# Moving the third layer's modulation weights from the experts to the second layer's mixers in a four-layer kernel

## The chip, the cores and the metric

One Trainium2 chip, one core of it. The metric is the device time of one execution in microseconds (us), the median of several runs. Lower is better.

## The reference

Four layers act on x of 256 tokens by 1024 features, all in float32: "first0" (a dense feed-forward), "first1" (eight experts, each token goes to two), "even" and "odd". Each layer first turns its conditioning vector into six modulation vectors; the third and fourth layers have a conditioning vector of their own, c_2.

```python
# layers 1 and 2 (first0, first1); layers 3 and 4 have the same form with c_2, ada_w_2
cond = silu(c)                                   # 1 x 1024
for layer in range(2):
    mod = cond @ w_ada[layer] + b_ada[layer]     # 1024 x 6144 weights
    shift_m, scale_m, gate_m, shift_f, scale_f, gate_f = split(mod, 6)
    h = rms_norm(x, norm_mix_g[layer]) * (1 + scale_m) + shift_m
    parts = split(h @ w_in[layer])               # the projection
    mixed = concat(four mixers of parts) @ w_out[layer]
    x = x + gate_m * mixed
    h = rms_norm(x, norm_ffn_g[layer]) * (1 + scale_f) + shift_f
    y = swiglu(h, ...) if layer == 0 else moe_swiglu(h, ...)   # 8 experts, top 2
    x = x + gate_f * y
x = rms_norm(x, final_norm_g)
cs = silu(c_2)
for i in range(2):                               # layers 3 (even) and 4 (odd)
    mod = cs @ ada_w_2[i] + ada_b_2[i]
    ...
```

## The kernel before

All weights lie in HBM as one stream of 1 MB slots (128 partitions x 2048 float32). SyncE loads them in order into a ring of six slots in SBUF, each slot when TensorE has released the slot six places ahead of it. A slot of a projection or of w_out is one product of 256 columns on TensorE; an expert has 14 chunks of 3 slots. The 6144 modulation values of a layer take 24 slots, and VectorE does them: each slot is two multiply-and-sum instructions with the conditioning row (`dot`). The first layer's 24 are 8 loaded ahead of all else and 16 in the ring between its own projection's slots; VectorE does these 16 at set places of its mixer work (`later_part`). For the third layer ScalarE loads three slots in each of the eight experts into a buffer of their own, and VectorE does them there; the second and fourth layers' are done likewise in the feed-forward of the layer ahead of them.

Of the kernel before, what the change touches and what calls it, by code (L numbers as in the profile page):

```python
# [13 lines left out]
D = 1024  # L14
KD = D // P
# [8 lines left out]
MOD_GROUP = 3  # L24
MOD_LATER = MOD_SLOTS - KD
D_FF = 2816
# [48 lines left out]


def stream_plan(plan):

    at, place = 0, {}

    def put(name, n):
        nonlocal at
        place[name] = at
        at += n
    for n, kind in enumerate(plan):
        if kind.startswith("first"):
            put(f"in{n}", 12)
        elif kind == "even":
            put(f"in{n}", GDN_QKV + GDN_Z + GDN_POOL)
        else:  # L90
            put(f"in{n}", ATT_HEADS // 2 * ATT_GROUPS * 3)
        if n == 0:
            put("mod_rest", MOD_LATER)
        put(f"out{n}", D // COLS)
        put(f"ffn{n}", 3 * (MOE_CHUNKS if kind == "first1" else DENSE_CHUNKS))
    place["end"] = at

    for n in range(len(plan)):
        put(f"mod{n}", MOD_SLOTS if n else KD)
    place["all"] = at  # L100
    return place


FIRST_ORDER = [int(i) if i.isdigit() else i for i in "0 1 m 2 m m 3 m 4 m m 5 m 6 m m 7 m m 8 m m 9 m m 10 m 11".split()]
FIRST_AT = [FIRST_ORDER.index(s) for s in range(12)]
LATER_AT = [i for i, s in enumerate(FIRST_ORDER) if s == "m"]
FIRST_SLOTS = len(FIRST_ORDER)
assert len(LATER_AT) == MOD_LATER

# [48 lines left out]
def build_program(nc, x_in, cond_in, params_in, consts_in, stream_in, out, plan=PLAN):  # L158
# [6 lines left out]
    with ExitStack() as ctx:  # L165
# [342 lines left out]
        def parts_before(m):  # L508

            return m * MOD_SLOTS  # L510

        def mod_ready(n):

            return mod_lead.at("m", n) if n else mod_rest.at("m", 0)
# [22 lines left out]
        EXPERT_ROUNDS = EXPERT_SLOTS // RING  # L537

        MOD_LOADS, MOD_SUMS = (1, 4, 7), (4, 7, 10)

# [36 lines left out]
        def _(sp):  # L577
# [22 lines left out]

            def load_first():

                for n in range(FIRST_SLOTS + RING):
                    if n >= RING:
                        before = FIRST_ORDER[n - RING]
                        if before == "m":
                            sp.wait_ge(mod_part, KD + LATER_AT.index(n - RING) + 1)
                        else:
                            sp.wait_ge(weights_used, before + 1)
                    sp.dma_start(ring[:, n % RING, :], stream_in[n]).then_inc(weights_here[n % RING], 16)  # L610

            if "first1" in plan:
                moe_end = moe_first + 3 * MOE_CHUNKS
                load_first()
                load(FIRST_SLOTS + RING, moe_end)
                with sp.If(more_tokens(sp)):

                    sp.wait_ge(weights_used, moe_end)
                    for n in range(RING):
                        sp.dma_start(ring[:, (moe_first + n) % RING, :], stream_in[moe_first + n])\  # L620
                          .then_inc(again_here[(moe_first + n) % RING], 16)
                    with sp.Fori(1, 3 * MOE_CHUNKS // RING) as i:
                        for r in range(RING):
                            sp.wait_ge(passes[1]["used"], (i - 1) * RING + r + 1)
                            sp.dma_start(ring[:, (moe_first + r) % RING, :],
                                         stream_in[bass.ds(i * RING + (moe_first + r), 1)]
                                         .rearrange("a p n -> p (a n)"))\
                              .then_inc(again_here[(moe_first + r) % RING], 16)
                    sp.wait_ge(passes[1]["used"], 3 * MOE_CHUNKS)
                load(moe_end, total_slots)  # L630
            else:
                load_first()
                load(FIRST_SLOTS + RING, total_slots)
            sp.wait_ge(*x_ready(len(norms)))
# [87 lines left out]
        def _(act):  # L722
# [50 lines left out]

            def load_condition():

                act.dma_start(later_cond, cond_in[1]).then_inc(cond_here, 16)

            def condition():

                act.wait_ge(cond_here, 16 * (cond_act.count + 1))  # L780
                act.activation(later_cond, later_cond, ACT.Silu).then_inc(*cond_act.step("cond"))

# [84 lines left out]
            def experts(r):  # L867
                m, base, next_layer = passes[r], (moe_first, 0)[r], plan.index("first1") + 1

# [31 lines left out]
                def visit(e):  # L901
                    def step(i, u, c):
                        g = e * EXPERT_CHUNKS + i * 2 + u
                        if isinstance(e, int) and e == 0 and r == 0 and c in (0, 2):
                            (load_condition if c == 0 else condition)()
                        if c in MOD_LOADS and r == 0 and next_layer < len(plan):
                            load_modulation(next_layer, e, [MOD_LOADS.index(c)])
                        two_on = not (isinstance(e, int) and e == EXPERTS - 1 and c in (EXPERT_CHUNKS - 2, EXPERT_CHUNKS - 1))
# [156 lines left out]
            def feed_forward(n, kind):  # L1065
# [19 lines left out]
                def visit(c, odd):  # L1085
                    final = isinstance(c, int) and c == DENSE_CHUNKS - 1
                    if plan[n] == "even" and isinstance(c, int) and c < 2:
                        (load_condition if c == 0 else condition)()
                    if n + 1 < len(plan) and not isinstance(c, int):
# [6 lines left out]
                    if not (isinstance(c, int) and c == 0) and not final:  # L1096
                        high(c, odd, 1)

                def tiles(c, odd):
# [35 lines left out]
        def _(pe):  # L1135
# [22 lines left out]
            def project(n, slots, token_major=(), places=4):  # L1158
                for s in slots:
                    if s >= places:  # L1160
                        pe.wait_ge(*proj_act.at("p", proj_before[n] + s - places))
                    product(place[f"in{n}"] + s if n else FIRST_AT[s], bank(s % places), hT, s in token_major)

# [340 lines left out]
            def out_product(n):  # L1504
                for s in range(4):
                    if n == 0 and s == 0:
                        pe.wait_ge(mod_part, KD + MOD_LATER)
                    product(place[f"out{n}"] + s, bank(s), yT, used=1 + MOD_LATER if n == 0 and s == 0 else 1)

# [224 lines left out]
        def _(dve):  # L1734
# [23 lines left out]
            def mod_parts(m, group, blocks):  # L1758

                row = cond[:, :] if plan[m].startswith("first") else later_cond  # L1760
                if not plan[m].startswith("first"):
                    dve.wait_ge(*cond_act.at("cond", m - 1))
                for b in blocks:
                    dve.wait_ge(mod_here[b], group * 16 + 16 * (KD * (m - 1) + 1))
                    dot(mod_ring[:, b, :], row,
                        lambda h: mod[:, bass.ds(group * (2 * MOD_GROUP) + (m * MODS + 2 * b + h), 1)])

            def later_part(l, count=1):

                if l:  # L1770
                    return
                for _ in range(count):
                    j = later_done[0]
                    later_done[0] += 1
                    at, a = LATER_AT[j], 2 * (KD + j)
                    dve.wait_ge(weights_here[at % RING], 16 * (at // RING + 1))
                    dot(ring[:, at % RING, :], cond[:, :], lambda h: mod[:, a + h:a + h + 1])

            later_done = [0]

# [281 lines left out]
            def experts(r):  # L2062
                m, next_layer = passes[r], plan.index("first1") + 1
                gate = mod_columns(plan.index("first1"), 5)
# [47 lines left out]
                def visit(e):  # L2112
                    def step(i, u, c):
# [11 lines left out]
                        if not is_last(e, c):  # L2125
                            low_down(3 * u + (5 if is_last(e, c + 1 if isinstance(c, int) else 0) else 7), g + 1)
                        if c in MOD_SUMS and r == 0 and next_layer < len(plan):
                            mod_parts(next_layer, e, [MOD_SUMS.index(c)])
                        if c in (0, 1) and not is_first(e):
# [180 lines left out]
            def out_update(n):  # L2310
                g = mod_columns(n, 2)
                dve.wait_ge(*mod_ready(n))
                for s in range(4):
                    dve.wait_ge(weights_used, place[f"out{n}"] + s + 1)
                    for t in range(2):
# [112 lines left out]
def lay_stream(a, plan):  # L2428
# [3 lines left out]
    def put(at, slots):  # L2432
        stream[at:at + len(slots)] = slots
    mods = {"first0": ("w_ada", 0), "first1": ("w_ada", 1), "even": ("ada_w_2", 0), "odd": ("ada_w_2", 1)}
    at_mod = [np.asarray(a[mods[k][0]][mods[k][1]]) for k in plan]
    first = row_slots(at_mod[0].T)
    put(place["mod0"], first[0:KD])
    for slot, to in zip(first[KD:], LATER_AT):
        stream[to] = slot
    for n, kind in enumerate(plan):  # L2440
        if n:
            put(place[f"mod{n}"], row_slots(at_mod[n].T))
        at = place[f"in{n}"]
        layer = 1 if kind in ("first1", "odd") else 0
        if kind.startswith("first"):
            w = a["w_in"][layer]
            for s in range(12):
                put(at + s if n else FIRST_AT[s], column_slots(w, COLUMN_OF[s], COLUMN_OF[s] + COLS))
            put(place[f"out{n}"], column_slots(a["w_out"][layer]))
        elif kind == "even":  # L2450
# [100 lines left out]
```

## Time and profile before

| | before |
|---|---|
| median of three runs | 2709.8 us (2706.08 to 2712.67) |
| the profiled execution | 2710.72 us, span 2708.9 us |
| TensorE busy | 2536.1 us (94%) |
| VectorE busy | 1638.8 us (60%) |
| ScalarE busy | 1123.6 us (41%) |
| DMA | 656.15 MB, mean 242 GB/s |

The span is the time on the chip that the profiler recorded for one execution; busy times are per engine and overlap. In the span the first layer's mixers run from about 40 us, the second layer's from about 418 us, the second layer's out product from 545.69 to 573.55 us, and the experts from about 600 to 1650 us. In the rows, DVE is VectorE, PE is TensorE with PEld its weight loads, ACT is ScalarE; x is a count of instructions, and PEclk is the granted clock of TensorE as a share of full speed.

### The profile page before, as it was taken

What the parts mean: (1) busy time and instruction counts of PE and PEld (TensorE: products, weight loads), DVE (VectorE), ACT (ScalarE), POOL (GpSimd) and SP (SyncE); (2) the same over time, 40 slices, a digit from 0 to 9 for tenths busy, and PEclk for the clock granted to TensorE, in tenths of its full rate; (3) what the DMA queues carried; (4) which work ended last, traced back from release to release, by engine and by line L of the source; (5) the groups of instructions that cost most, each with busy time, mean ns of one, the idle gap of its engine ahead of it and who ended that gap; (6) DMA issues with size and microseconds to landing.
All of it is one profiled execution on the core that took longest, in us unless ns stands there. A gap on an engine that the chain in (4) does not pass through costs nothing.

```text
span 2708.9 us, 36565 instructions
## 1 busy us (share of the span) xinstructions
PE 2536.1 (94%) x13796; PEld 2125.5 (78%) x13796; DVE 1638.8 (60%) x1948; ACT 1123.6 (41%) x1387; POOL 331.0 (12%) x99
## 2 busy tenths in 40 slices
PE   5999999989999999999999997967999899988999
PEld 3879997877777777777777775856899788886998
DVE  5832764337777777777777775343289777761222
ACT  3213113126656565565555564212321446642221
POOL 0005440000000000000000000010445100000543
PEclk8989999889999999999999998988999999998999
DMA  8745873229999999999999995300578434331442
GB/s 345 301 153 226 331 297 124 78 80 380 352 369 348 369 344 375 343 373 344 373 340 373 340 373 187 123 33 1 192 291 325 177 140 140 130 120 62 171 171 93
DMA packets 90382, 656.15 MB, mean 242 GB/s; under 512 B 10032, under 2 KB 10288, under 8 KB 10800
## 3 DMA queue, kind: packets, MB, share of 16 engines
q1 hardware_dynamic: 77472, 564.17, 55.2%
q10 hardware_dynamic: 12816, 90.68, 8.3%
q8 instruction: 65, 1.06, 0.2%
q14 instruction: 29, 0.24, 0.0%
HBM read 653.76 MB, written 1.05 MB: 242 GB/s over the span
## 4 chain that ended last, share of the span: by engine, by line
PE 68%; issue 19%; POOL 6%; DMA 3%; DVE 2%; ACT 2%; ACTq 0%; POOLq 0%; DVEq 0%; SPq 0%
PE bank L1137 67%; POOL ring_rounded L706 5%; DMA ring<-stream_dram 2%; DMA consts<-consts_dram 1%; PE bank L1596 1%; DVE rstd L1795 0%; DVE work L1748 0%; ACT ff_mid L1044 0%; DVE xT L1742 0%; ACT ff_silu L1043 0%; ACT cond_rounded L892 0%; ACT work_rounded L747 0%; PE bank L1463 0%; DVE work L1742 0%; DVE work L2288 0%
## 5 line engine op out<-in xcount | busy, mean ns | idle before, releaser
L1137 PE MATMUL bank<-proj_rounded 128*128 128x512 f32 (+1 forms) x1376 | 442.7, 361 | 0.0
L1137 PE MATMUL bank<-ring_rounded,proj_rounded 128*128 128x512 f32 x896 | 351.2, 392 | 0.0
L1736 DVE TENSOR_TENSOR ring_rounded<-ring,hT_rounded 128x2048 fp32r<-128x2048 f32 x112 | 256.8, 2292 | 144.1 <-ACT hT_rounded L883 144.0
L1137 PE MATMUL bank<-hT_rounded,proj_rounded 128*128 128x512 f32 x896 | 338.8, 439 | 3.7 <-DVE proj_rounded L1736 2.0
L1137 PEld LDWEIGHTS bank<-proj_rounded 128*128 128x128 f32 x1376 | 260.4, 189 | 33.6
L1137 PE MATMUL bank<-yT_rounded,ring_rounded 128*128 128x256 f32 x960 | 271.6, 283 | 0.0
L1137 PE MATMUL bank<-hT,ring 128*128 128x256 f32 x1088 | 256.0, 398 | 10.4 <-ACT hT L771 10.4
L1736 DVE TENSOR_TENSOR ring_rounded<-ring,proj_rounded 128x2048 fp32r<-128x2048 f32 x112 | 256.6, 2291 | 2.0 <-ACT proj_rounded L883 0.4
L1137 PEld LDWEIGHTS bank<-hT,ring 128*128 128x128 f32 x1088 | 217.3, 201 | 49.9 <-issue 18.0
L1137 PE MATMUL bank<-ff_hid,ring 128*128 128x256 f32 x1056 | 232.9, 379 | 0.0
L1137 PEld LDWEIGHTS bank<-hT_rounded,proj_rounded 128*128 128x128 f32 x896 | 169.4, 189 | 64.5 <-issue 23.7
L1137 PEld LDWEIGHTS bank<-ff_hid,ring 128*128 128x128 f32 x1056 | 198.4, 190 | 25.9
L883 ACT ACTIVATE hT_rounded<-ring 128x2048 fp32r<-128x2048 f32 x112 | 215.1, 1920 | 6.6 <-PE bank L1137 5.6
L883 ACT ACTIVATE proj_rounded<-ring 128x2048 fp32r<-128x2048 f32 x112 | 213.6, 1907 | 1.2 <-PE bank L1137 0.8
L1137 PE MATMUL bank<-ring,ff_hid 128*128 128x512 f32 x448 | 210.2, 591 | 0.0
L1137 PEld LDWEIGHTS bank<-ring_rounded,proj_rounded 128*128 128x128 f32 x896 | 169.4, 189 | 50.3 <-issue 19.6
L1137 PEld LDWEIGHTS bank<-yT_rounded,ring_rounded 128*128 128x128 f32 x960 | 184.1, 192 | 0.0
L1748 DVE SCALAR_TENSOR_TENSOR work<-work 128x1024 f32<-128x1024 f32 x96 | 166.3, 1779 | 1.8 <-DMA work<-stream_dram 1.8
L892 ACT ACTIVATE cond_rounded<-ring 128x1024 fp32r<-128x1024 f32 x112 | 119.1, 1063 | 108.1 <-PE bank L1137 94.8
L1137 PE MATMUL bank<-cond_rounded,ff_hid_rounded 128*128 128x512 f32 x448 | 158.6, 395 | 4.4 <-DVE ff_hid_rounded L1736 4.4
L706 POOL TENSOR_TENSOR ring_rounded<-ring,proj_rounded 128x2048 fp32r<-128x2048 f32 x30 | 144.3, 4818 | 137.5 <-ACT proj_rounded L1079 137.5
L673 POOL COPY ff_hid<-proj 128x4 f32<-128x4 f32 (+1 forms) x2 | 0.4, 192 | 1309.1 <-ACT proj L794 1309.0
(287 smaller groups left out, 4669.0 us busy)
## 6 DMA issues: line engine op xcount, KB each, us to landing
ring<-stream_dram SPq DMA_DIRECT2D x537, 1024.0 KB, 5.4
work<-stream_dram ACTq DMA_DIRECT2D x80, 1024.0 KB, 9.0
params<-params_dram ACTq DMA_DIRECT2D x1, 1728.5 KB, 28.5
consts<-consts_dram ACTq DMA_DIRECT2D x1, 1568.0 KB, 37.4
xT<-x_dram ACTq DMA_DIRECT2D x1, 1024.0 KB, 10.0
work<-cond_dram ACTq DMA_DIRECT2D x2, 512.0 KB, 5.3
out_dram<-xT SPq DMA_DIRECT2D x1, 1024.0 KB, 3.9
consts<-consts_dram ACTq DMA_DIRECT2D x1, 577.0 KB, 31.9
```

The source lines that it names most:

```text
L673: pool.tensor_copy(d[:, j:4, 0:lag], src[:, j:4, 0:lag])
L706: pool.tensor_tensor(ring_r[:, at, :], ring[:, at, :], f32(w_high[r]), ALU.subtract)\
L883: act.activation(up_high[half], ring[:, (moe_first + s + half) % RING, :], ACT.Copy)\
L892: act.activation(down_high[:, :], ring[:, (moe_first + s) % RING, 0:D], ACT.Copy)\
L1137: return pe.matmul(o, lhsT=a, rhs=b, start=start, stop=stop, skip_group_check=True)
L1596: last = pe.transpose(bank(4 + u, j * P, j * P + P), ff_mid[:, u, j * P:j * P + P], const("ident"))
L1736: return dve.tensor_tensor(o, a, b, op)
L1748: last = dve.scalar_tensor_tensor(half, half, 1.0, row, ALU.mult, ALU.mult, accum_out=column(h))
```

## The change

The third layer's 24 modulation slots go into the ring of the second layer: 16 between its projection's slots, as in the first layer, and 8 between its four out slots. VectorE does the 16 at the same places of its mixer work, and the 8 in `out_update`: four ahead of the first out slot's update, two ahead of the second, two ahead of the third. TensorE's last out product waits until all 24 are done, since its release counts for them too. The loads and products in the experts go. Silu of c_2 is taken at the end of the first layer's feed-forward, in the row that held silu of c.

```diff
+FIRST_PE = 12 + D // COLS
+SLOT_ORDER = {
+    "first0": slot_order("0 1 m 2 m m 3 m 4 m m 5 m 6 m m 7 m m 8 m m 9 m m 10 m 11 12 13 14 15"),
+    "first1": slot_order("0 1 m 2 m m 3 m 4 m m 5 m 6 m m 7 m m 8 m m 9 m m 10 m 11 "
+                         "m m m m 12 m m 13 m m 14 15"),
+}
+MOD_IN = {"first0": (0, KD), "first1": (2, 0)}
...
+            def load_mixers(n):
+                kind, start = plan[n], place[f"in{n}"]
+                order, (m, part) = SLOT_ORDER[kind], MOD_IN[kind]
+                for i in range(len(order) + RING):
+                    at, before = start + i, i - RING
+                    if before < 0:
+                        if at >= RING:
+                            sp.wait_ge(weights_used, at - RING + 1)
+                    elif order[before] == "m":
+                        sp.wait_ge(mod_part, parts_before(m) + part + MOD_AT[kind].index(before) + 1)
+                    else:
+                        sp.wait_ge(weights_used, start + order[before] + 1)
+                    sp.dma_start(ring[:, at % RING, :], stream_in[at]).then_inc(weights_here[at % RING], 16)
...
 # ScalarE, experts: the loads go; end of the first feed-forward: silu of c_2
-                        if isinstance(e, int) and e == 0 and r == 0 and c in (0, 2):
-                            (load_condition if c == 0 else condition)()
-                        if c in MOD_LOADS and r == 0 and next_layer < len(plan):
-                            load_modulation(next_layer, e, [MOD_LOADS.index(c)])
+                    if n == 0 and final:
+                        act.wait_ge(mod_part, parts_before(2))
+                        load_condition(cond[:, :])
...
 # TensorE, out_product
-                    if n == 0 and s == 0:
-                        pe.wait_ge(mod_part, KD + MOD_LATER)
-                    product(place[f"out{n}"] + s, bank(s), yT, used=1 + MOD_LATER if n == 0 and s == 0 else 1)
+                    used = 1
+                    if plan[n].startswith("first") and s == 3:
+                        used += len(MOD_AT[plan[n]])
+                        pe.wait_ge(mod_part, parts_before(3 if n else 1))
+                    product(slot_at(n, 12 + s) if plan[n].startswith("first") else place[f"out{n}"] + s, bank(s), yT,
+                            used=used)
...
 # VectorE: later_part now works in both first layers; experts and out_update
+                n, (m, part) = firsts[l], MOD_IN[plan[firsts[l]]]
                 if l:
-                    return
+                    dve.wait_ge(*cond_act.at("cond", 1))
                 for _ in range(count):
-                    j = later_done[0]
-                    later_done[0] += 1
-                    at, a = LATER_AT[j], 2 * (KD + j)
+                    j = later_done[l]
+                    later_done[l] += 1
+                    at, a = place[f"in{n}"] + MOD_AT[plan[n]][j], m * MODS + 2 * (part + j)
...
-                        if c in MOD_SUMS and r == 0 and next_layer < len(plan):
-                            mod_parts(next_layer, e, [MOD_SUMS.index(c)])
...
                 for s in range(4):
-                    dve.wait_ge(weights_used, place[f"out{n}"] + s + 1)
+                    if plan[n] == "first1":
+                        later_part(1, (4, 2, 2, 0)[s])
+                    dve.wait_ge(weights_used, out_released(n, s))
```

## Rows read from the trace of the kernel before

**Rows 1.** Windows, busy time of each engine: one expert.
```profile
core 0: us, PE busy (x) PEld busy (x) DVE busy (x) ACT busy (x) POOL busy (x), PEclk, DMA share, GB/s
...
725.00:857.00 132.00, 132.00 (x558) 98.97 (x557) 100.60 (x96) 79.24 (x89) 0.00 (x0) 1.00 0.94 358
```

**Rows 2.** Windows again: first layer's mixers (two stretches), then the second layer's.
```profile
70.00:130.00 60.00, 59.80 (x438) 49.29 (x437) 53.34 (x122) 13.50 (x24) 3.72 (x3) 0.97 0.81 322
130.00:165.00 35.00, 35.00 (x223) 29.93 (x221) 20.13 (x26) 4.27 (x6) 0.00 (x0) 0.80 0.41 150
...
450.00:480.00 30.00, 29.94 (x189) 24.88 (x191) 12.01 (x28) 9.27 (x18) 2.04 (x2) 1.00 0.40 141
480.00:545.00 65.00, 64.09 (x472) 53.38 (x470) 25.92 (x60) 9.09 (x13) 0.00 (x0) 0.87 0.18 65
```

**Rows 3.** Costliest groups (count, busy, mean ns), then VectorE's timeline at the out product.
```profile
L1748 DVE SCALAR_TENSOR_TENSOR work<-work 128x1024 f32<-128x1024 f32 x96 | 166.3, 1779 | 1.8 <-DMA work<-stream_dram 1.8
...
544.90 0.69 DVE L1736 TENSOR_TENSOR yT<-work,proj 128x512 f32<-128x512 f32 x1 [2.04 <-ACT proj L794]
573.60 0.87 DVE L1742 SCALAR_TENSOR_TENSOR xT<-bank,mod,xT 128x256 f32<-128x256 f32 x2 [6.03 <-PE bank L1137]
```

More of the change, by code:

```diff
@@ L24 @@
 MOD_GROUP = 3
-MOD_LATER = MOD_SLOTS - KD
 D_FF = 2816
@@ L74, in ffn_slots, with slot_order @@
     return up, down, first, first + 3 * chunks - 1
+def slot_order(text):
+    order = [int(i) if i.isdigit() else i for i in text.split()]
+    assert [i for i in order if i != "m"] == list(range(FIRST_PE))
+    return order
+FIRST_PE = 12 + D // COLS
[4 more added lines that the diff above has]
+}
+PE_AT = {kind: [order.index(i) for i in range(FIRST_PE)] for kind, order in SLOT_ORDER.items()}
+MOD_AT = {kind: [i for i, what in enumerate(order) if what == "m"] for kind, order in SLOT_ORDER.items()}
+MOD_IN = {"first0": (0, KD), "first1": (2, 0)}
 def stream_plan(plan):
@@ L86, in stream_plan @@
         if kind.startswith("first"):
-            put(f"in{n}", 12)
+            put(f"in{n}", len(SLOT_ORDER[kind]))
         elif kind == "even":
@@ L91, in stream_plan @@
             put(f"in{n}", ATT_HEADS // 2 * ATT_GROUPS * 3)
-        if n == 0:
-            put("mod_rest", MOD_LATER)
-        put(f"out{n}", D // COLS)
+        if not kind.startswith("first"):
+            put(f"out{n}", D // COLS)
         put(f"ffn{n}", 3 * (MOE_CHUNKS if kind == "first1" else DENSE_CHUNKS))
@@ L98, in stream_plan @@
     for n in range(len(plan)):
-        put(f"mod{n}", MOD_SLOTS if n else KD)
+        put(f"mod{n}", (KD, MOD_SLOTS, 0, MOD_SLOTS)[n])
     place["all"] = at
     return place
[L104 to L108, printed above, removed]
 def constant_columns():
@@ L510, in parts_before, with slot_at, out_released @@
             return m * MOD_SLOTS
+        def slot_at(n, s):
+            return place[f"in{n}"] + (PE_AT[plan[n]][s] if plan[n].startswith("first") else s)
+        def out_released(n, s):
+            return (place[f"in{n}"] + 12 if plan[n].startswith("first") else place[f"out{n}"]) + s + 1
         def mod_ready(n):
@@ L537, in build_program @@
         EXPERT_ROUNDS = EXPERT_SLOTS // RING
-        MOD_LOADS, MOD_SUMS = (1, 4, 7), (4, 7, 10)
         def each_expert(eng, visit):
@@ L599, in load @@
                     sp.dma_start(ring[:, n % RING, :], stream_in[n]).then_inc(weights_here[n % RING], 16)
[L601 to L610, printed above, removed]
+            def load_mixers(n):
[11 more added lines that the diff above has]
+                    sp.dma_start(ring[:, at % RING, :], stream_in[at]).then_inc(weights_here[at % RING], 16)
+                return start + len(order) + RING
             if "first1" in plan:
                 moe_end = moe_first + 3 * MOE_CHUNKS
-                load_first()
-                load(FIRST_SLOTS + RING, moe_end)
+                load(load_mixers(0), place["in1"])
+                load(load_mixers(1), moe_end)
                 with sp.If(more_tokens(sp)):
@@ L631, in _ @@
             else:
-                load_first()
-                load(FIRST_SLOTS + RING, total_slots)
+                load(load_mixers(0), total_slots)
             sp.wait_ge(*x_ready(len(norms)))
@@ L772, in norm, with load_condition, condition @@
                        .then_inc(*shift_act.step(f"h{k}"))
-            def load_condition():
-                act.dma_start(later_cond, cond_in[1]).then_inc(cond_here, 16)
-            def condition():
+            def load_condition(row):
+                act.dma_start(row, cond_in[1]).then_inc(cond_here, 16)
+            def condition(row):
                 act.wait_ge(cond_here, 16 * (cond_act.count + 1))
-                act.activation(later_cond, later_cond, ACT.Silu).then_inc(*cond_act.step("cond"))
+                act.activation(row, row, ACT.Silu).then_inc(*cond_act.step("cond"))
             def load_modulation(m, group, blocks=range(MOD_GROUP)):
@@ L867, in experts @@
             def experts(r):
-                m, base, next_layer = passes[r], (moe_first, 0)[r], plan.index("first1") + 1
+                m, base = passes[r], (moe_first, 0)[r]
                 def evacuate_tokens(e):
@@ L1087, in visit @@
                     if plan[n] == "even" and isinstance(c, int) and c < 2:
-                        (load_condition if c == 0 else condition)()
+                        (load_condition if c == 0 else condition)(later_cond)
+                    if n == 0 and final:
+                        act.wait_ge(mod_part, parts_before(2))
+                        load_condition(cond[:, :])
                     if n + 1 < len(plan) and not isinstance(c, int):
@@ L1097, in visit @@
                         high(c, odd, 1)
+                    if n == 0 and final:
+                        condition(cond[:, :])
                 def tiles(c, odd):
@@ L1161, in project @@
                         pe.wait_ge(*proj_act.at("p", proj_before[n] + s - places))
-                    product(place[f"in{n}"] + s if n else FIRST_AT[s], bank(s % places), hT, s in token_major)
+                    product(slot_at(n, s), bank(s % places), hT, s in token_major)
             def norm(n, which):
@@ L1761, in mod_parts @@
                 if not plan[m].startswith("first"):
-                    dve.wait_ge(*cond_act.at("cond", m - 1))
+                    dve.wait_ge(*cond_act.at("cond", 2))
                 for b in blocks:
-                    dve.wait_ge(mod_here[b], group * 16 + 16 * (KD * (m - 1) + 1))
+                    dve.wait_ge(mod_here[b], group * 16 + 16 * (KD * (m // 2) + 1))
                     dot(mod_ring[:, b, :], row,
@@ L1768, in later_part @@
             def later_part(l, count=1):
+                n, (m, part) = firsts[l], MOD_IN[plan[firsts[l]]]
                 if l:
-                    return
+                    dve.wait_ge(*cond_act.at("cond", 1))
                 for _ in range(count):
-                    j = later_done[0]
-                    later_done[0] += 1
-                    at, a = LATER_AT[j], 2 * (KD + j)
+                    j = later_done[l]
+                    later_done[l] += 1
+                    at, a = place[f"in{n}"] + MOD_AT[plan[n]][j], m * MODS + 2 * (part + j)
                     dve.wait_ge(weights_here[at % RING], 16 * (at // RING + 1))
                     dot(ring[:, at % RING, :], cond[:, :], lambda h: mod[:, a + h:a + h + 1])
-            later_done = [0]
+            later_done = [0, 0]
             def add_bias(m, first, end):
@@ L2062, in experts @@
             def experts(r):
-                m, next_layer = passes[r], plan.index("first1") + 1
+                m = passes[r]
                 gate = mod_columns(plan.index("first1"), 5)
@@ L2435, in lay_stream @@
     at_mod = [np.asarray(a[mods[k][0]][mods[k][1]]) for k in plan]
[L2436 to L2439, printed above, removed]
     for n, kind in enumerate(plan):
-        if n:
-            put(place[f"mod{n}"], row_slots(at_mod[n].T))
+        rows = row_slots(at_mod[n].T)
+        if n != 2:
+            put(place[f"mod{n}"], rows[:KD] if n == 0 else rows)
         at = place[f"in{n}"]
@@ L2447, in lay_stream @@
             for s in range(12):
-                put(at + s if n else FIRST_AT[s], column_slots(w, COLUMN_OF[s], COLUMN_OF[s] + COLS))
-            put(place[f"out{n}"], column_slots(a["w_out"][layer]))
+                stream[at + PE_AT[kind][s]] = column_slots(w, COLUMN_OF[s], COLUMN_OF[s] + COLS)[0]
+            for s, slot in enumerate(column_slots(a["w_out"][layer])):
+                stream[at + PE_AT[kind][12 + s]] = slot
+            m, part = MOD_IN[kind]
+            for slot, to in zip(row_slots(at_mod[m].T)[part:], MOD_AT[kind]):
+                stream[at + to] = slot
         elif kind == "even":
```

## The prediction

> TensorE bounds both places that the change touches. In an expert it is busy 132.00 us of a 132 us window, although VectorE (100.60 us) and the DMA engines (share 0.94) carry the third layer's modulation there too [rows 1]. So taking three slots out of each expert frees engines that nobody waits for; I allow 2 us in all for small stalls.
>
> In the second layer's mixers VectorE has room: it is busy 25.92 us of the 65 us before the out product. The first layer shows what 16 slots between the projections cost: its mixers issue 438 + 223 = 661 matmuls in 95 us, the second layer's, without such slots, 189 + 472 = 661 in 95 us [rows 2]. I count 2 us.
>
> The loss is behind the mixers. Before, the last yT is ready at 545.6 us and the last out update ends at 574.5, 28.9 us later, which is the four products of TensorE [rows 3]. Afterwards VectorE has eight slots to do in that stretch, after yT because it works in order: two instructions of 1.78 us each, 3.56 us a slot, 28.5 us. TensorE's fourth product waits for all of them and for two updates ahead of it (1.7 us), then takes 7 us, and the last update 0.9: 38.1 us, so 9 us more [rows 3]. Nothing else runs meanwhile, and the next norm needs that update. Sum: 9 + 2 - 2 = +9 us.
>
> The strongest way to the other side: the experts are in truth bound by transfers at that 0.94 share, and the busy TensorE rows hide waits; 24 slots of 1.05 MB at 358 GB/s would then give back 70 us less the 11, a time of about 2651 us [rows 1].
>
> I forecast 2718 us, between 2709 and 2726. Chances: faster 0.1, within 0.2% 0.2, slower 0.7.

## The result, and the profile after

| | before | after |
|---|---|---|
| median of 17 runs | 2704.68 us (2700.0 to 2712.67) | 2711.39 us (2705.49 to 2714.17) |
| ratio to before | | 1.0020, 95% interval 1.0012 to 1.0029 |
| the profiled execution | 2710.72 us, span 2708.9 us | 2711.33 us, span 2709.5 us |
| last yT ready to last out update, second layer | 28.9 us | 36.3 us |
| first transpose to last ScalarE split of an expert's weights | 1038.12 us | 1034.86 us |

By the ratio the kernel became slower by about 5 us (3 to 8). The profiled execution of before lies 6 us above the median of its kernel, so the two spans, 0.6 us apart, don't show the change; the lengths of stretches do. The two lowest rows of the table are taken from the timelines: 574.47 - 545.59, 582.12 - 545.82, 1653.05 - 614.93 and 1655.45 - 620.59. For the last two, the first transpose and the start of the last split (ScalarE's copy of a slot into a rounded high part), before and then after:

```profile
614.93 0.44 PE L1596 MATMUL bank<-consts,ff_mid 128*128 128x128 f32 x2
...
1653.05 1.06 ACT L892 ACTIVATE cond_rounded<-ring 128x1024 fp32r<-128x1024 f32 x1 [2.78 <-PE bank L1137]
```

```profile
620.59 0.44 PE L1619 MATMUL bank<-consts,ff_mid 128*128 128x128 f32 x2
...
1655.45 1.06 ACT L911 ACTIVATE cond_rounded<-ring 128x1024 fp32r<-128x1024 f32 x1 [2.78 <-PE bank L1157]
```

Windows of the kernel after; columns as in [rows 1] and [rows 2]:

```profile
450.00:480.00 30.00, 29.94 (x183) 24.93 (x182) 28.59 (x57) 9.27 (x18) 3.58 (x2) 1.00 0.79 314
480.00:545.00 65.00, 64.32 (x484) 53.43 (x472) 44.05 (x92) 9.00 (x13) 0.00 (x0) 0.87 0.58 228
545.00:583.00 38.00, 31.92 (x138) 27.53 (x139) 22.50 (x42) 3.33 (x9) 0.00 (x0) 0.91 0.90 337
730.00:862.00 132.00, 132.00 (x557) 99.01 (x556) 93.84 (x84) 79.24 (x89) 0.00 (x0) 1.00 0.89 334
```

In the mixers (first two rows) VectorE's busy time rises to 28.59 and 44.05 us and TensorE keeps its pace, as [rows 2] let expect. In an expert VectorE and the DMA engines carry less and TensorE's 132.00 us stay. The third row is the out stage: TensorE is idle for 6 of 38 us there, and the DMA engines are 90% busy.

VectorE's timeline of the kernel after, the counterparts of [rows 3]:

```profile
545.13 0.69 DVE L1759 TENSOR_TENSOR yT<-work,proj 128x512 f32<-128x512 f32 x1 [2.04 <-ACT proj L813]
...
581.24 0.88 DVE L1765 SCALAR_TENSOR_TENSOR xT<-bank,mod,xT 128x256 f32<-128x256 f32 x2 [6.10 <-PE bank L1157]
```

TensorE's timeline, out product of the second layer (start, duration, instructions, in brackets the idle time before them and what ended it), before and then after, and between them the window of before:

```profile
545.69 27.86 PE L1137 MATMUL bank<-yT,ring 128*128 128x256 f32 x128 [1.46 <-issue]
```

```profile
545.00:575.00 30.00, 29.31 (x136) 25.85 (x137) 4.17 (x10) 3.23 (x8) 0.00 (x0) 1.00 0.44 146
```

```profile
545.92 7.14 PE L1157 MATMUL bank<-yT,ring 128*128 128x256 f32 x32 [1.46 <-issue]
558.23 22.90 PE L1157 MATMUL bank<-yT,ring 128*128 128x256 f32 x96 [5.16 <-DMA ring<-stream_dram]
580.96 3.62 PE L1157 MATMUL bank<-hT,consts 128*128 128x256 f32 x16
```

The first of the four products (32 instructions) runs at once. Then TensorE waits 5.16 us, for a transfer into the ring and not for VectorE. The other three take 22.90 us, where before all four took 27.86 us, so three took 20.9: 2 us more, at a granted clock that is 0.91 over the stretch and was 1.00 before.

The chain that ended last, same stretch, after:

```profile
545.74 4.67 DVE ring L1771 x8
550.41 0.02 issue
550.43 7.75 DMA ring<-stream_dram
558.18 0.04 issue
558.23 23.98 PE bank L1157 x101
```

It names the reason. The second out slot (13 in the order of the diff) can only be loaded into the ring place of the second modulation slot behind the mixers. VectorE releases that place 4.67 us after yT, and the load takes another 7.75 us.

### The profile page after: what moved, and what is told of

Read it like the earlier page. It is cut to its first block, busy times and chain, and to the rows that moved or that the text cites. A ratio compares the mean times of both kernels' runs of the same rounds, so it can differ in the third digit from the quotient of the medians.

```text
span 2709.5 us, 36349 instructions
## 1 busy us (share of the span) xinstructions
PE 2533.2 (93%) x13796; PEld 2124.1 (78%) x13796; DVE 1646.9 (61%) x1948; ACT 1122.8 (41%) x1387; POOL 332.8 (12%) x99
## 4 chain that ended last, share of the span: by engine, by line
PE 70%; issue 18%; POOL 6%; DVE 2%; ACT 2%; DMA 1%; ACTq 0%; POOLq 0%; DVEq 0%
PE bank L1157 69%; POOL ring_rounded L725 6%; DMA consts<-consts_dram 1%; PE bank L1619 1%; DVE rstd L1819 0%; ACT ff_mid L1059 0%; DVE xT L1765 0%; DMA ring<-stream_dram 0%; ACT ff_silu L1058 0%; ACT work_rounded L766 0%; PE bank L1483 0%; DVE work L1765 0%; DVE work L2310 0%; DVE ring L1771 0%; ACTq L746 0%
## 5 line engine op out<-in xcount | busy, mean ns | idle before, releaser
L725 POOL TENSOR_TENSOR ring_rounded<-ring,work_rounded 128x2048 fp32r<-128x2048 f32 x30 | 143.2, 4788 | 114.8 <-ACT work_rounded L1094 114.8
```

The source lines that it names most:

```text
L725: pool.tensor_tensor(ring_r[:, at, :], ring[:, at, :], f32(w_high[r]), ALU.subtract)\
```

## The experiments

Four kernels ran on one chip beside the kernel before (median there 2707.02 us of 33 runs, 11 runs of each experiment).

**The out slots earlier in the ring.** All work is done as in the changed kernel.

```diff
-                         "m m m m 12 m m 13 m m 14 15"),
+                         "m m m 12 13 m m m 14 m m 15"),
```

> The changed kernel with one edit: the order of the ring in the second layer's out stage is m m m 12 13 m m m 14 m m 15, in place of m m m m 12 m m 13 m m 14 15. The same eight modulation slots are done on VectorE in the same places, and the same bytes are loaded. Theory (ring order): the loss in the out stage is TensorE waiting 5.16 us for out slot 13, whose load starts only when VectorE has released the second modulation slot behind the mixers, and the lower clock behind that wait. With slot 13 loaded while the mixers still run, the wait closes: from the last yT to the last out update about 31 to 32 us instead of 36.3, and the time is 4 to 5 us below the changed kernel, near 1.001 of the kernel before. Rival (the mechanism of the prediction: eight slots of VectorE in series behind yT, which the fourth product waits for): the stage stays at 36 us or more, and the time stays within 1 us of the changed kernel, 1.002 to 1.0025 of the kernel before.

Measured: 2704.50 us, ratio to before 0.9992 (0.9982 to 1.0002). TensorE's timeline, and VectorE's last yT and last update (same columns):

```profile
540.81 14.05 PE L1157 MATMUL bank<-yT,ring 128*128 128x256 f32 x64 [1.46 <-issue]
555.87 7.17 PE L1157 MATMUL bank<-yT,ring 128*128 128x256 f32 x32 [1.00 <-DMA ring<-stream_dram]
563.74 7.14 PE L1157 MATMUL bank<-yT,ring 128*128 128x256 f32 x32 [0.70 <-DMA ring<-stream_dram]
```

```profile
540.02 0.69 DVE L1759 TENSOR_TENSOR yT<-work,proj 128x512 f32<-128x512 f32 x1 [2.04 <-ACT proj L813]
...
570.99 0.88 DVE L1765 SCALAR_TENSOR_TENSOR xT<-bank,mod,xT 128x256 f32<-128x256 f32 x2 [6.80 <-PE bank L1157]
```

The stage takes 571.87 - 540.71 = 31.2 us, as the theory said, with the same eight slots on VectorE, and the products run at 7.0 to 7.2 us each again. The interval of the time doesn't meet that of the changed kernel. So 5.1 of the stage's 7.4 us were the order of the ring, and the rival, VectorE's work in series, falls: it would have left the stage at 36 us. Of the other 2.3 us, 1.70 are two shorter waits for transfers.

The time fell further than expected (near 1.001 of the kernel before). The gain, 0.28% between the two ratios (7.6 us, each ratio uncertain by some 0.1%), is larger than the 5.1 us of the stage but not clear of it. In the profiled execution the last yT also came 5.1 us earlier than in the changed kernel (540.71 against 545.82), with a higher granted clock near the end of the mixers, and the time from the experts' last split to the end was 4.7 us longer. Whether the new order moves either isn't shown, so the reading rests on the stage and not on the whole time. TensorE's windows (us, busy, granted clock, DMA share, GB/s), the changed kernel and then this one:

```profile
520.00:541.00 21.00, 21.00 (x110) 0.73 0.29 104
```

```profile
520.00:541.00 21.00, 19.54 (x83) 0.86 0.30 107
```

**Only the 16 slots between the projection's slots.** Leaves out the last third of the third layer's modulation.

```diff
-                         "m m m m 12 m m 13 m m 14 15"),
+                         "12 13 14 15"),
...
-                        later_part(1, (4, 2, 2, 0)[s])
+                        if s == 0:
+                            dve.memset(mod[:, 2 * MODS + 32:3 * MODS], 0.0).then_inc(mod_part, 8)
```

> The changed kernel without the eight modulation slots between the out slots: they are neither loaded nor multiplied, so the last third of the third layer's modulation is left out (zeros and the bias stand for it); the 16 between the projection's slots stay. Theory: all of the loss is in the out stage, so the stage from the last yT to the last update goes back to 28.9 us, the time falls about 7 us below the changed kernel, and the last yT stays at 545.8 us in the span. Rival (the 16 slots in the mixers cost too, by VectorE's work or the ring's order): the last yT comes later than in the kernel without any of them, and the time stays above it by 2 us or more.

Measured: 2702.14 us, ratio 0.9988 (0.9979 to 0.9998). The out stage, yT to the last update, took 573.84 - 544.96 = 28.9 us, and the last yT came at 544.96 us, not later than in the kernel without these slots below (546.21 us).

```profile
544.27 0.69 DVE L1759 TENSOR_TENSOR yT<-work,proj 128x512 f32<-128x512 f32 x1 [2.04 <-ACT proj L813]
...
572.96 0.88 DVE L1765 SCALAR_TENSOR_TENSOR xT<-bank,mod,xT 128x256 f32<-128x256 f32 x2 [6.03 <-PE bank L1157]
```

The place of yT in the span also holds what the first layer took. From ScalarE's square root in the norm ahead of the second layer's mixers to the last yT it is 545.59 - 415.24 = 130.35 us before, 545.82 - 415.56 = 130.26 in the changed kernel and 544.96 - 414.37 = 130.59 here. The 16 slots in the mixers cost nothing that can be seen.

**Without the third layer's modulation at all.** The kernel before without the 24 loads and the 48 instructions; the modulation is left out, only its bias stays.

```diff
-                        if c in MOD_LOADS and r == 0 and next_layer < len(plan):
-                            load_modulation(next_layer, e, [MOD_LOADS.index(c)])
...
-                        if c in MOD_SUMS and r == 0 and next_layer < len(plan):
-                            mod_parts(next_layer, e, [MOD_SUMS.index(c)])
...
+                if m == 2:
+                    dve.memset(mod[:, a:b], 0.0).then_inc(mod_part, MOD_SLOTS)
```

> The kernel before without the third layer's modulation in the experts, and without it anywhere else: its 24 loads and 48 multiply-and-sum instructions are left out, zeros and the bias stand for it. It prices what the experts give back. Theory: the stalls seen in the experts of the kernel before (about 0.65 us each, in seven of eight experts, 4.8 us in all in the profiled execution) are typical, so the time is 4 to 5 us below the kernel before, ratio 0.9983. Rival: that profiled execution, which lies 6 us above the median of its kernel, had more of them than most; then the time is 0 to 2 us below the kernel before, ratio 0.9993 to 1.0, and the experts take as long as in the changed kernel.

Measured: 2703.19 us, ratio 0.9987 (0.9978 to 0.9996), so 3.5 us (1 to 6) below before. That lies between the two expected ratios, and the interval holds both. The trace is sharper. From the first transpose to the last split the experts take 1650.43 - 615.53 = 1034.90 us, against 1038.12 before and 1034.86 after the change: the modulation cost the experts 3.2 us. The rest of the 4.8 us that I read from before and after lies ahead of that stretch, at the start of the experts, where no modulation had run: from the first expert matmul to the first transpose 12.09 us before and in this kernel, 10.54 after the change, at a higher granted clock. Windows of some 24 matmuls there, before, then after (columns as in [rows 1]; 0.76 and 1.00 is the clock):

```profile
603.00:610.00 7.00, 7.00 (x24) 5.44 (x24) 0.84 (x4) 1.92 (x1) 0.00 (x0) 0.76 0.17 46
```

```profile
610.00:616.00 6.00, 5.82 (x24) 4.43 (x24) 1.36 (x5) 1.95 (x2) 0.00 (x0) 1.00 0.30 96
```

**The loads kept, VectorE's instructions left out.** A write of zeros stands for each slot of the third layer's modulation.

```diff
                 for b in blocks:
                     dve.wait_ge(mod_here[b], group * 16 + 16 * (KD * (m - 1) + 1))
+                    if m == 2:
+                        dve.memset(mod[:, 2 * MODS:3 * MODS], 0.0).then_inc(mod_part, 1)
+                        continue
```

> The kernel before with the 24 loads in the experts kept, but without VectorE's 48 multiply-and-sum instructions there (a short write of zeros stands for each slot, so the third layer's modulation is left out). It tells what the experts' stalls come from. If they come from VectorE's instructions standing ahead of the split of the expert's weights, the stalls go and the time is that of the kernel without loads and instructions. If they come from the transfers, which the 24 loads make late, ScalarE still waits about 13 us in all for the ring in the experts, and the time is that of the kernel before, within 1 us.

Measured: 2704.57 us, ratio 0.9989 (0.9978 to 1.0001), and the experts take 1650.32 - 615.45 = 1034.87 us, like the kernel without modulation. The time alone doesn't decide, since its interval holds 1; the length of the experts does. Who waited for whom in the experts (us in total, times, longest), before and then this kernel:

```profile
ACT cond_rounded L892 <- DMA ring<-stream_dram: 13.2, 7, 2.5
...
PE bank L1137 <- DVE ff_hid_rounded L1736: 4.4, 6, 2.3
```

```profile
ACT cond_rounded L892 <- DMA ring<-stream_dram: 13.6, 7, 2.8
...
PE bank L1137 <- DVE ff_hid_rounded L1736: 2.3, 1, 2.3
```

ScalarE waits for the ring as long as before, yet TensorE's five short waits for VectorE, 2.0 us in all, are gone (the one that is left, 2.3 us, is at the end of the last expert and stands in both kernels). Where the other 1.2 of the 3.2 us went isn't shown. The loads alone cost nothing. How the two work together shows in the chain of the kernel before, at one such place:

```profile
1599.27 9.84 DMA ring<-stream_dram
...
1609.13 1.07 ACT cond_rounded L892
...
1611.37 2.06 DVE work L1748 x3
...
1613.74 0.21 DVE ff_hid_rounded L1736
...
1614.09 6.15 PE bank L1137 x22
```

A ring slot lands late (9.84 us), ScalarE splits it late, and VectorE, which works in order, has a modulation slot to do (`L1748`) before the small subtraction (`ff_hid_rounded`) that TensorE needs.

## Why the prediction was right in its direction and wrong in size and mechanism

The change was forecast to cost 8 us (0.30%, from a first median of 2709.8 us; its terms add up to 9); it cost 0.20% (0.12 to 0.29). With more runs the kernel before measured 2704.68 us, so 5 of the 6.6 us between the forecast of 2718 and the measured 2711.39 are the starting point.

**Main cause of the measured outcome.** In the out stage of the second layer, from its last mixer result (yT) to the last update, TensorE waits 5.16 us for its second weight slot, and its next three products then run 2 us slower at a lower granted clock. The stage grows from 28.9 to 36.3 us. The slot is late because of the order in the ring of six: its place is free only when VectorE has done the second modulation slot behind the mixers, 4.67 us after the last mixer result, and the load takes 7.75 us from there. With the same loads and the same work on VectorE, but this slot three places earlier in the ring, the stage took 31.2 us and the kernel 0.9992 (0.9982 to 1.0002) of the time before, against 1.0020 (1.0012 to 1.0029). With the stage's eight modulation slots left out it took 28.9 us, and the kernel 0.9988 (0.9979 to 0.9998). Against the 7.4 us stand 3.2 us that the experts give back.

**Step: VectorE's eight slots in the out stage cost 28.5 us in series, and TensorE's fourth product waits for them, +9 us.** This step failed. The stage did grow, by 7.4 us, but not by this path: the fourth product followed the third without a wait, and the one wait, 5.16 us, was the second product's, for its weight slot. That the growth came near the forecast 9 us, and that the direction came out right with it, is luck.

The price was too high as well. I priced an instruction at the 1.78 us mean of its group. That mean mixes two places. The group's instances in the kernel before, first in the experts, then in the third layer's feed-forward (ns, minimum/median/maximum):

```profile
L1748 DVE SCALAR_TENSOR_TENSOR work<-work x48: 1215/1219/1224, 660.2 to 1638.8; 128x1024 f32<-128x1024 f32 x48
```

```profile
L1748 DVE SCALAR_TENSOR_TENSOR work<-work x48: 1211/1215/5629, 1972.1 to 2119.6; 128x1024 f32<-128x1024 f32 x48
```

The price in the experts is 1.22 us; the mean is drawn up by single instances of up to 5.63 us in the feed-forward. There GpSimd subtracts weights at the same time, as its timeline and VectorE's show:

```profile
2027.12 10.09 POOL L706 TENSOR_TENSOR ring_rounded<-ring,proj_rounded 128x2048 fp32r<-128x2048 f32 x2 [9.35 <-ACT proj_rounded L1079]
```

```profile
2028.58 4.15 DVE L1748 SCALAR_TENSOR_TENSOR work<-work 128x1024 f32<-128x1024 f32 x1 [0.36 <-DMA work<-stream_dram]
...
2032.66 5.63 DVE L1748 SCALAR_TENSOR_TENSOR work<-work 128x1024 f32<-128x1024 f32 x1
...
2038.22 1.21 DVE L1748 SCALAR_TENSOR_TENSOR work<-work 128x1024 f32<-128x1024 f32 x1
```

The first two of the three instructions start while GpSimd is busy (until 2037.21) and take 4.15 and 5.63 us; the next, behind it, takes 1.21. The Trainium skill, "SBUF — State Buffer", section "Who interferes with whom", says that a VectorE instruction with two SBUF inputs contends with a GpSimd instruction that reads SBUF; this trace agrees, 5.63 against 1.21 us. GpSimd is idle in the changed kernel's out stage (busy 0.00 us from 545 to 583). So a slot cost 2.3 us there, eight of them 18.3 us, and VectorE was done at 572.8 us, before TensorE came to its fourth product.

What the step left out is when each out slot could be loaded into the ring. In the rows of before nothing hinted at it, because TensorE ran its four products there without a wait; the order in the diff and the six places did.

**Step: the experts are bound by TensorE, and give back 2 us.** Right in kind: 24 loads fewer shortened the experts by 0.3% only, and the rival (experts bound by transfers, 70 us to win) is refuted. The size was 3.2 us: without any modulation in them the experts took 1034.90 us instead of 1038.12. The transfers alone don't cost it: with the loads kept and only VectorE's instructions left out they took 1034.87 us. Whether VectorE's instructions alone would cost it, without loads that land late, no run shows.

**Step: the 16 slots in the mixers cost 2 us.** They cost nothing visible: with only these 16 in place the kernel took 0.9988 (0.9979 to 0.9998) of the time before, with no modulation for the third layer at all 0.9987 (0.9978 to 0.9996). These intervals can't rule out 2 us, but from the norm ahead of the second layer's mixers to the last yT it was 130.35 us before and 130.26 after. The comparison with the first layer's mixers, which already had such slots, was the right evidence.

**The sum.** By the traces +7.4 (out stage) - 3.2 (experts) - 1.6 (a higher clock in the first expert's start, 10.54 instead of 12.09 us) comes to +2.6 us; the timed runs say +3.2 to +7.8. The remainder isn't settled. Stretches whose code the change doesn't touch vary by as much: the time from the experts' last split to the end was 1055.85 us before, 1054.05 after and 1058.75 us in the kernel with the out slots earlier.

## What to carry to other kernels

Before moving work into a ring of buffers, write down for each slot which earlier slot's place it takes and who releases that one; a transfer that starts only when the consumer is already near makes it wait, here 5.16 us for a load of 7.75 us, and with three of the four needed slots one to three places earlier the waits came to 1.70 us. Read the price of an instruction from the minimum and maximum in a stretch where the other engines do what they do where it will run, not from the mean of its group. And a slot of work on an engine that isn't the bottleneck can still stand ahead of a short instruction that the bottleneck waits for.

## What was unexpected in the hardware

The wait cost more than its length. Behind 5.16 us of idle time the granted clock of TensorE was 0.50, the lower of its two levels, until about 562 us, and three products took 22.90 us instead of 20.9. TensorE's windows after the change (us, busy, granted clock, DMA share, GB/s):

```profile
545.00:551.00 6.00, 5.08 (x24) 1.00 0.76 258
551.00:558.00 7.00, 2.06 (x10) 0.81 1.03 375
558.00:562.00 4.00, 3.77 (x9) 0.50 0.96 399
562.00:566.00 4.00, 4.00 (x20) 0.98 1.01 428
```

With the slots earlier in the ring, and waits of 1.00 and 0.70 us, it stayed at 1.00 from 545 to 575 us. At the experts' start it went the other way: the same matmuls took 10.54 us after the change and 12.09 before, at a granted clock of 1.00 and 0.76, with no change in their own code or waits. In both kernels the clock was low from 602 to 606 us of the span (0.62 before, 0.50 after) and high from 606 to 612 (0.97 and 0.96); the change had moved the first of these matmuls from 602.84 to 610.05 us, behind the rise.
